# A two-layer decoder trunk on eight cores: the input laid out by column groups and loaded ahead of the weights, most of one embedding stage moved ahead of a down projection, and the last stage cut into smaller groups

## The chip, the cores and the metric

The kernel runs on the 8 cores of one Trainium2 chip (two dies of four cores). Each core computes one of the 8 prompt sequences and 16 of the 128 sample tokens; nothing is exchanged between cores. The metric is the device time of the slowest core in microseconds (us).

## The reference

Activations are 1024 wide, a prompt sequence has 2048 positions, there are 2 layers, and the hidden width of the feed-forward parts is 2816.

```
def trunk_layer(x, p, ...):
    x = x + 0.5 * rms_norm(swiglu(rms_norm(x, f1_pre), f1_wg, f1_wu, f1_wd), f1_post)
    h = rms_norm(x, m_pre);  z = h @ w_in
    # group A: short gated convolution; group B: chunked spatial gating; group C: Conformer convolution
    mix = concat(y_a, y_b, y_c) @ w_out
    x = x + rms_norm(mix, m_post)
    x = x + 0.5 * rms_norm(swiglu(rms_norm(x, f2_pre), f2_wg, f2_wu, f2_wd), f2_post)
    gate = sigmoid(rms_norm(x, e_pre) @ e_wg)
    x = x + rms_norm(gate * (p @ e_wp), e_post)
```

All of x (and the states) is an output, so the result of the last embedding of the last layer has to be stored.

## The kernel before

**Tiling.** x is held transposed in SBUF in float32: 128 partitions (part of the model width, 8 blocks k or m) by columns (positions). A core's 2048 + 16 columns are two halves: half 0 with 1040 columns in three groups of 512, 272 and 256 columns, half 1 with two groups of 512 (`GROUPS`, entries are first column, width, first position, prompt columns, sample columns). A matmul takes a 128x128 weight tile and one group's columns.

**Stages.** A stage is named by layer, kind and half. For each layer: U1 and D1 (up and down projection of the first feed-forward part), I and O (mixer in and out), U2 and D2, and P (the embedding: gate matmuls `Pg`, 8 per output block, and `Pp`, 2 per output block). The order in which TensorE does them is written out in `make_plan`: for layer 1 it is ... U2 half 0, D2 half 0, U2 half 1, D2 half 1, P half 0, P half 1. In layer 0 P half 0 stands between U2 half 1 and D2 half 1, and P half 1 inside layer 1. In a down projection the blocks m run outermost and the groups inside; in P of layer 1 the groups run outermost.

**Boundaries.** Behind each D, O and P stage, every group has a chain on the other engines: the sum of squares of the result (ScalarE `sq` or `sy2`, VectorE `fo`, one ones-matmul `ST`, or 8 ones-matmuls `SY` for P), then `LY` (ln and exp on ScalarE, in place in a PSUM bank), eight times `t` (VectorE, result times gain times norm) and `xa` (GpSimd, x += t; in the last P every second one on VectorE), then, unless the layer was the last, the squares of x (`xq` on ScalarE, `xf` on VectorE, `SX` on TensorE), `LX` (ln, exp) and eight `h` (VectorE, the normalised bf16 input of the next stage). At the very beginning the same second part runs as stage N on the x that comes in. In the last P a `store` (SyncE's DMA queue) follows each `xa`. TM (4), TB, SQY (2 each) and SQX (3) are buffers in turn.

**Queues.** Every engine works its list strictly in order. `arrange` makes the five lists with a model of times (`step_us`, and a DMA pipe in which a weight slot takes 3.3 us and lands 1.9 us later); it may look 3 steps ahead on TensorE and 14 on the other engines. `chain` and `boundary` lay down first times. Weights stream through a ring of 7 slots of 1 MB in HBM (512 KB as bf16 in SBUF), loaded from GpSimd's queue (step `W`), each issue waiting for the last reader of the slot's previous tenant. The embedding needs 4 slots EG, one EP and one PT (p) per copy; `eg_copy` says which copy a group reads.

**The head.** SyncE issues the four pieces of x for group 0 (2 blocks each, rows of 2 KB) with three small constant loads behind the first, waits for them, issues group 1 with the sample columns, and so on. GpSimd issues weights 0, 5 and 6 at once; weight 1 waits for the second piece of x, weight 2 for the fourth, weights 3 and 4 for groups 1 and 2. The x of half 1 is asked for behind the fourth `gmul` of group 0. U1 of half 0 does weights 0 to 3 for group 0, then for group 1, then for group 2, then the rest for all groups together.

The lines that the rows name: L1153 `Ug`/`Uu`, L1163 `D`, L1178 `SX`, L1185 `SY`, L1301 `Pg`, L1311 `Pp` (TensorE); L1324 table loads, L1345 `silu`, L1375/L1378 ln and exp, L1392/L1395 `xq`, L1476 `th`, L1482 `sy2` (ScalarE); L1561 `gmul`, L1589 `t`, L1594 `xa`, L1607 `xf`, L1614 `h`, L1744 `y2` (VectorE); L1823 weights, L1831 `xa`, L1839 `sy2` (GpSimd); L1878 stores, L1896 x (SyncE).

## Time and profile before

| | |
|---|---|
| median of 3 runs | 2635.29 us (2634.28 to 2635.32) |
| the profiled execution | 2635.72 us |
| its span, slowest core (7) | 2634.2 us |
| the eight cores' spans | 2624.2 to 2634.2 us |
| TensorE busy | 2503.1 us (95%) |
| VectorE, ScalarE, GpSimd busy | 1136.5, 1095.1, 692.7 us |
| DMA, mean | 79 GB/s |

All times below are of core 7 and count from the span's start. "Busy" of TensorE is wider than its pace, since the ends of pipelined matmuls are modelled: a matmul is listed with 379 ns where the next begins after 216 ns.

### The profile page before, as it was taken

Reading aid. Unit: us, or ns where it says so; the run is one execution under the profiler, and the core shown is the slowest. Engines: PE = TensorE matmul, PEld = TensorE weight load, DVE = VectorE, ACT = ScalarE, POOL = GpSimd, SP = SyncE. Lnnn points to the kernel's source line nnn. Section 1 sums busy time; section 2 is a strip of 40 time slices with the busy share of each in tenths; the row PEclk is TensorE's granted clock in tenths of the full one; section 3 lists DMA queues with packets and bytes.
Section 4 is the critical chain, followed back from the end, with each engine's and each line's share of the span. In section 5 each row is a group of like instructions: output and inputs, shape, how many; then the busy total and the mean of one; then the engine's idle time right before and its main releaser. Section 6 shows DMA issues by size and latency. Waiting matters only on the chain.

```text
span 2634.2 us, 45287 instructions; the slowest of 8 cores (2624.2 to 2634.2 us)
## 1 busy us (share of the span) xinstructions
PE 2503.1 (95%) x15301; PEld 1387.9 (53%) x15301; DVE 1136.5 (43%) x2369; ACT 1095.1 (42%) x1976; POOL 692.7 (26%) x883
## 2 busy tenths in 40 slices
PE   6899999988999999999999999998999999999985
PEld 3566544455446665445566554444554666644442
DVE  3421531276765215326432545116666621352167
ACT  4312521375764125325422543126585512441264
POOL 0000400165462003114300431005546300220054
PEclk9999999999999999999999999999999999999998
DMA  7543444423364444455354644443335544444413
GB/s 172 94 88 70 81 81 72 81 42 61 70 90 78 76 68 82 75 89 97 65 88 80 117 74 80 75 70 65 66 65 66 89 74 69 83 77 77 72 41 113
DMA packets 71168, 209.07 MB, mean 79 GB/s; under 512 B 12672, under 2 KB 18720, under 8 KB 70912
## 3 DMA queue, kind: packets, MB, share of 16 engines
q0 software_dynamic: 53872, 186.69, 42.5%
q1 hardware_dynamic: 17072, 19.49, 2.6%
q8 instruction: 129, 2.11, 0.3%
q14 instruction: 95, 0.78, 0.1%
HBM read 384.16 MB, written 9.63 MB: 149 GB/s over the span
## 4 chain that ended last, share of the span: by engine, by line
PE 83%; DVE 5%; ACT 4%; issue 4%; DMA 2%; POOL 2%; SPq 0%; DVEq 0%; ACTq 0%; POOLq 0%
PE PS L1153 46%; PE PS L1163 23%; PE PS L1291 3%; PE PS L1301 3%; ACT L1324 2%; DMA XS<-xT 2%; PE PS L1250 2%; PE PS L1202 1%; POOL XS L1831 1%; PE PS L1311 1%; PE PS L1224 1%; DVE TB L1589 1%; DVE HS L1614 1%; DVE STATS L1679 1%; PE PS L1242 0%
## 5 line engine op out<-in xcount | busy, mean ns | idle before, releaser
L1153 PE MATMUL PS<-HS,RING 128*128 128x512 bf16 (+2 forms) x7040 | 1245.0, 339 | 12.6 <-ACT TM L1345 9.1
L1153 PEld LDWEIGHTS PS<-HS,RING 128*128 128x128 bf16 x7040 | 689.9, 98 | 560.1 <-issue 24.7
L1163 PE MATMUL PS<-HID,RING 128*128 128x512 bf16 (+2 forms) x3520 | 617.0, 338 | 0.0
L1823 POOL DMA_DIRECT2D RING<-W x351 | 190.3, 543 | 1613.0 <-PE PS L1153 913.4
L1561 DVE TENSOR_TENSOR HID<-TM,PS 128x512 bf16<-128x512 f32 (+2 forms) x440 | 256.1, 583 | 686.4 <-PE PS L1153 675.1
L1345 ACT ACTIVATE TM<-PS 128x512 f32<-128x512 f32 (+2 forms) x440 | 225.1, 514 | 751.5 <-PE PS L1153 748.0
L1163 PEld LDWEIGHTS PS<-HID,RING 128*128 128x128 bf16 x3520 | 344.4, 98 | 269.7
L1831 POOL TENSOR_TENSOR XS<-XS,TB 128x512 f32<-128x512 f32 (+2 forms) x300 | 313.9, 1062 | 151.3 <-DVE TB L1589 148.1
L1572 DVE TENSOR_TENSOR PS<-SQY,PS 128x512 f32<-128x512 bf16 (+2 forms) x180 | 106.4, 591 | 421.8 <-ACT SQY L1356 421.0
L1356 ACT ACTIVATE SQY<-PS 128x512 bf16<-128x512 f32 (+2 forms) x210 | 107.9, 515 | 403.7 <-PE PS L1163 377.5
L1324 ACT ACT_TABLE_LOAD x166 | 213.0, 1283 | 4.0 <-PEq L860 1.1
L1614 DVE SCALAR_TENSOR_TENSOR HS<-XS,VECT,PS 128x512 bf16<-128x512 f32 (+2 forms) x320 | 188.1, 637 | 43.1 <-ACT PS L1378 42.1
L1395 ACT ACTIVATE SQX<-XS 128x512 bf16<-128x512 f32 (+2 forms) x283 | 147.0, 542 | 89.7 <-DVE PS L1607 39.8
L1202 PE MATMUL PS<-HS,RING 128*128 128x512 bf16 (+2 forms) x800 | 149.5, 341 | 11.5 <-DVE HID L1624 2.7
L1607 DVE TENSOR_TENSOR PS<-SQX,PS 128x512 f32<-128x512 bf16 (+2 forms) x222 | 131.5, 592 | 25.3 <-ACT SQX L1395 15.7
L1301 PE MATMUL PS<-HS,RING 128*128 128x512 bf16 (+2 forms) x640 | 126.9, 342 | 0.3 <-DVE HID L1744 0.3
L1202 PEld LDWEIGHTS PS<-HS,RING 128*128 128x128 bf16 x800 | 77.7, 98 | 80.6 <-issue 22.3
L1291 PE MATMUL PS<-HID,RING 128*128 128x512 bf16 (+2 forms) x640 | 116.2, 338 | 2.8 <-ACT HS L1363 2.4
L1301 PEld LDWEIGHTS PS<-HS,RING 128*128 128x128 bf16 x640 | 63.5, 99 | 51.2 <-issue 1.0
L1291 PEld LDWEIGHTS PS<-HID,RING 128*128 128x128 bf16 x640 | 61.5, 98 | 49.5 <-issue 4.5
L1242 PE MATMUL PS<-RING,HS 128*128 128x512 bf16 (+1 forms) x272 | 65.7, 385 | 13.4 <-ACT TM L1461 7.8
L1224 PE MATMUL PS<-HID,RING 64*64 64x512 bf16 (+2 forms) x1488 | 61.5, 313 | 8.8 <-DVE HID L1652 8.7
(122 smaller groups left out, 1517.8 us busy)
## 6 DMA issues: line engine op xcount, KB each, us to landing
RING<-W POOLq DMA_DIRECT2D x351, 512.0 KB, 6.0
XS<-xT SPq DMA_DIRECT2D x12, 512.0 KB, 13.2
yT<-XS SPq DMA_DIRECT2D x24, 256.0 KB, 2.6
XS<-xT SPq DMA_DIRECT2D x8, 256.0 KB, 8.5
yT<-XS SPq DMA_DIRECT2D x16, 128.0 KB, 1.9
RING<-pT POOLq DMA_DIRECT2D x2, 512.0 KB, 7.2
ccsh<-sc SPq DMA_DIRECT2D x2, 464.0 KB, 5.5
RING<-pT POOLq DMA_DIRECT2D x2, 384.0 KB, 5.5
```

Source lines behind the costliest of these rows:

```text
L1153: ins = mm(pbank(st, 0, n), wtile(l, (name, j), s, (0 if kind == "Ug" else 1024) + k * 128), Hk(s, g, k), start=k == 0, stop=k == KC - 1)
L1163: ins = mm(pbank(st, 0, n), wtile(l, (name, u // 16), s, (u % 16) * 128), HJ(s, g, j), start=j == 0, stop=j == JC - 1)
L1202: ins = mm(pbank(st, 0, n), wtile(l, key, s, o + k * 128), Hk(s, g, k), start=k == 0, stop=k == KC - 1)
L1291: ins = mm(pbank(st, 0, n), wtile(l, ("O", m // 2), s, (m % 2) * 1024 + k * 128), MIX(s, k, g), start=i == 0, stop=i == KC - 1)
L1301: ins = mm(pbank(st, 0, n), wtile(l, ("EG", m // 2), w, (m % 2) * 1024 + k * 128), Hk(s, g, k), start=k == 0, stop=k == KC - 1)
L1324: eng.preload_act_table_set(names[0])
L1345: eng.activation(out=TM[buf[st]][:, 0:n], in_=pbank(("Ug", ph, g, j), 0, n), func=AF.Silu).then_inc(inc, 1)
L1395: eng.activation(out=SQX[buf[st]][:, 0:n], in_=X(s, g, m), func=AF.Square).then_inc(inc, 1)
L1561: tt(out=HJ(s, g, j), in0=TM[buf["silu", ph, g, j]][:, 0:n], in1=pbank(("Uu", ph, g, j), 0, n), op=ALU.mult).then_inc(inc, 1)
L1614: stt(out=Hk(s, g, k), in0=X(s, g, k), scalar=gain_next(ph, k), in1=sbank(ph, g), op0=ALU.mult, op1=ALU.mult).then_inc(inc, 1)
L1823: eng.dma_start(out=dst[:, 0:SLOT], in_=Wd[l * NW + WPOS[key]]).then_inc(sem, 16)
L1831: eng.tensor_tensor(out=X(s, g, m), in0=X(s, g, m), in1=TB[buf["t", ph, g, m]][:, 0:n], op=ALU.add).then_inc(sem_of(st), 1)
```

## The change

1. **Layout.** x and y are in HBM as one array of 128 rows, group by group and block by block, so that a piece of x is one run per partition (4 KB for 512 columns) and the sample columns are part of group 1; XS in SBUF has the same layout. p is one array too. The three constant loads become one (the mask for the mixer stays apart), which stands behind the second piece of x. ScalarE waits for the constants only where it reads them.
2. **Order of the first loads.** Weight 0 waits for the second piece of x, weight 1 for the fourth, weight 2 for weight 0, weights 3 and 4 for groups 1 and 2 as before; x of group 1 waits for weight 0, of group 2 for weight 1. The plan has every weight behind the one before it, so weights 5 and 6 no longer stand in front.
3. **Down projections** run the last 2 blocks m (the last 4 in D2 of half 1 in layer 1) group by group.
4. **Embedding of layer 1.** Groups 0 and 1 of half 0 go ahead of D2 of half 1. Group 2 stays behind it, and with half 1 reads a second copy of the weights (7 loads more in place of 1; 6 more in all). Half 1 is a stage of its own, number 2 (`LAST`), with groups of 512, 256 and 256 columns.
5. **Statistics.** In D2 of half 1 in layer 1, group 1 sums the squares of x on TensorE (8 `SX`) in a bank of its own; every third `xa` of that stage is on VectorE. In layer 1, GpSimd has 2 of 8 `sy2` in place of 4.
6. **Planner.** TensorE's window is 14 steps, ones-matmuls come first among equals, a weight load is planned only when the one before it has landed, and the chain of D2 of half 1 in layer 1 has a higher rank.

```diff
@@ the plan
+GROUPS.append([(0, 512, 0, 512, 0), (512, 256, 512, 256, 0), (768, 256, 768, 256, 0)])
-        for m in range(KC):
-            for g, (c0, n, _, _, _) in enumerate(GROUPS[s]):
+        last = KC - (4 if (l, f, s) == (L - 1, "2", 1) else 2)
+        for g, m in [(g, m) for m in range(last) for g in G] + [(g, m) for g in G for m in range(last, KC)]:
...
-                dve = final and i % 2 == 1
+                dve = final and i % 2 == 1 or ph == (L - 1, "D2", 1) and i % 3 == 2
...
-        if l < L - 1:
-            embed(l, 0)
+        embed(l, 0, (0, 1, 2) if l < L - 1 else (0, 1))
         down(l, "2", 1)
-        if l == L - 1:
-            embed(l, 0)
-            embed(l, 1)
+    embed(L - 1, 0, (2,))
+    embed(L - 1, LAST, (0, 1, 2))
...
 def eg_copy(ph, g):
     l, name, s = ph
-    return 0 if l == L - 1 else 2 * s + (1 if g else 0)
+    if l == L - 1:
+        return (0, 0) if s == 0 and g < 2 else (1, 1)
+    return 2 * s + (1 if g else 0), s
 def sy_pool(ph, m):
-    return ph[0] == L - 1 and m % 2 == 1
+    return ph[0] == L - 1 and m % 4 == 3
@@ arrange
+    loads = [st for st in old["pool"] if st[0] == "W"]
+    for a, b in zip(loads, loads[1:]):
+        pending[b].append(a)
-                if len(window) >= (1 if e == "sp" else 3 if e == "pe" else 14):
+                if len(window) >= (1 if e == "sp" else 14):
@@ GpSimd's queue
-                elif i == 1:
-                    pool.wait_ge(("x", 0, 0, 1))
-                elif i == 2:
-                    pool.wait_ge(("x", 0, 0, 3))
-                elif i == 3:
-                    pool.wait_ge(("x", 0, 1, 3), ("xs",))
-                elif i == 4:
-                    pool.wait_ge(("x", 0, 2, 3))
+                elif i < 5:
+                    pool.wait_ge((("x", 0, 0, 1), ("x", 0, 0, 3), ("W", 0), ("x", 0, 1, 3), ("x", 0, 2, 3))[i])
@@ SyncE's queue
                 if s == 0 and g:
-                    sp.wait_ge(("x", 0, g - 1, 3))
+                    sp.wait_ge(("W", g - 1))
                 for kk in range(4):
-                    eng.dma_start(out=XS[s][:, 2 * kk:2 * kk + 2, c0:c0 + npr],
-                                  in_=xv[:, 2 * kk:2 * kk + 2, TT * s + t0:TT * s + t0 + npr]).then_inc(sems[f"d_x{s}{g}{kk}"], 16)
-                    if s == 0 and g == 0 and kk == 0:
-                        consts()
+                    o = 8 * c0 + 2 * kk * n
+                    eng.dma_start(out=XS[s][:, o:o + 2 * n], in_=xG[:, KC * NTS[0] * s + o:KC * NTS[0] * s + o + 2 * n]).then_inc(sems[f"d_x{s}{g}{kk}"], 16)
+                    if s == 0 and g == 0 and kk == 1:
+                        eng.dma_start(out=VECt[:], in_=VECd).then_inc(sems["d_consts"], 16)
```

## Rows read from the trace of the kernel before

**Rows 1.** The page's first part: busy time, share of the span, instructions.

```profile
PE 2503.1 (95%) x15301; PEld 1387.9 (53%) x15301; DVE 1136.5 (43%) x2369; ACT 1095.1 (42%) x1976; POOL 692.7 (26%) x883
```

**Rows 2.** Windows: length, then PE, PEld, DVE, ACT, POOL busy, clock, DMA, GB/s.

```profile
0.00:50.00 50.00, 25.67 (x86) 8.89 (x86) 12.09 (x30) 18.89 (x35) 4.09 (x11) 1.00 0.79 160
50.00:100.00 50.00, 40.30 (x270) 27.05 (x271) 25.10 (x47) 22.48 (x42) 3.17 (x6) 0.90 0.69 148
...
550.00:600.00 50.00, 41.02 (x265) 21.23 (x257) 33.42 (x133) 40.78 (x65) 29.48 (x38) 0.96 0.20 34
...
2512.30:2627.80 115.50, 82.85 (x443) 43.23 (x441) 91.64 (x147) 70.27 (x113) 60.17 (x58) 0.90 0.26 79
```

**Rows 3.** Timeline of the head: start, duration, engine, line, operation, idle before.

```profile
1.55 1.79 POOL L1823 DMA_DIRECT2D RING<-W  x3 [0.87 <-POOLq L860]
...
22.44 0.53 POOL L1823 DMA_DIRECT2D RING<-W  x1 [2.58 <-DMA XS<-xT]
...
26.27 12.43 PE L1153 MATMUL PS<-HS,RING 128*128 128x512 bf16 x32 [2.35 <-DVE HS L1614]
...
33.71 24.04 SPq L1896 DMA_DIRECT2D XS<-xT  x12
...
61.30 0.53 POOL L1823 DMA_DIRECT2D RING<-W  x1 [16.68 <-PE PS L1153]
...
77.03 1.15 ACT L1395 ACTIVATE SQX<-XS 128x512 bf16<-128x512 f32 x2 [7.27 <-DMA XS<-xT]
...
78.91 5.76 PE L1153 MATMUL PS<-HS,RING 128*128 128x512 bf16 x16 [4.46 <-ACT TM L1345]
...
100.95 105.96 PE L1153 MATMUL PS<-HS,RING 128*128 128x512 bf16 x720
```

**Rows 4.** DMA queues from 0 to 90 us: packets, MB, share of 16 engines.

```profile
q0 software_dynamic: 1728, 6.29, 41.9%
q1 hardware_dynamic: 6800, 8.54, 37.2%
```

**Rows 5.** Chain that ended last, in order of time: start, duration, what.

```profile
2436.10 75.99 PE PS L1163 x352
...
2525.22 1.73 PE PS L1301 x8
...
2621.60 0.74 DVE TB L1589
...
2624.21 0.74 DVE TB L1589
```

**Rows 6.** Timeline of one wait in layer 0's embedding, and of the tail.

```profile
1193.14 0.39 PE L1311 MATMUL PS<-RING 128*128 128x272 bf16 x2 [1.99 <-DVE SH L1744]
...
2547.38 2.06 DVE L1614 SCALAR_TENSOR_TENSOR HS<-XS,VECT,PS 128x512 bf16<-128x512 f32 x3 [0.96 <-ACT PS L1378]
...
2579.82 2.06 DVE L1614 SCALAR_TENSOR_TENSOR HS<-XS,VECT,PS 128x512 bf16<-128x512 f32 x3 [0.56 <-ACT PS L1378]
...
2607.46 0.59 PE L1311 MATMUL PS<-RING 128*128 128x512 bf16 x2
...
2627.01 0.69 DVE L1594 TENSOR_TENSOR XS<-XS,TB 128x512 f32<-128x512 f32 x1
```

**Rows 7.** VectorE from 2512 to 2628 us by shape: count, busy us, mean ns, idle.

```profile
L1594 DVE TENSOR_TENSOR XS<-XS,TB 128x512 f32<-128x512 f32 x12 | 12.1, 1008 | 0.9
L1614 DVE SCALAR_TENSOR_TENSOR HS<-XS,VECT,PS 128x512 bf16<-128x512 f32 x16 | 11.3, 740 | 1.5 <-ACT PS L1378 1.5
...
L1744 DVE SCALAR_TENSOR_TENSOR HID<-TM,PS 128x512 f32<-128x512 f32 x14 | 9.6, 684 | 1.9 <-ACT TM L1476 1.3 <-PE PS L1311 0.3
L1607 DVE TENSOR_TENSOR PS<-SQX,PS 128x512 f32<-128x512 bf16 x12 | 8.2, 687 | 0.4 <-ACT SQX L1395 0.4
...
L1589 DVE SCALAR_TENSOR_TENSOR TB<-HID,VECT,PS 128x256 f32<-128x256 f32 x8 | 3.6, 473 | 0.0
...
...
L1594 DVE TENSOR_TENSOR XS<-XS,TB 128x256 f32<-128x256 f32 x4 | 2.4, 604 | 0.1
```

More of the change, by code:

```diff
@@ L30, with half, part, apart @@
 NTS = [TT + NS, TT]
+LAST = 2
+GROUPS.append([(0, 512, 0, 512, 0), (512, 256, 512, 256, 0), (768, 256, 768, 256, 0)])
+NTS.append(TT)
+XG = KC * (2 * TT + NS)
+def half(s):
+    return min(s, 1)
+def part(s, g):
+    return (g, 0) if s < LAST else ((0, 0), (1, 0), (1, 256))[g]
+def apart(ph, g):
+    return ph == (L - 1, "D2", 1) and g == 1
+def pe_stat(ph, g):
+    return ph == (0, "N", 0) or ph == (L - 1, "D2", 1) and g == 1
 NSLOT = 7
@@ L400, in embed @@
             order = [(0, m) for m in range(KC)] + [(g, m) for m in range(KC) for g in (1, 2)]
+        elif s == 0 and len(groups) > 1:
+            order = [(g, m) for m in range(KC) for g in groups]
         else:
[L402 removed]
+            order = [(g, m) for g in groups for m in range(KC)]
         for g, m in order:
             n = GROUPS[s][g][1]
+            banks = (0, 1, 2) if tail else (0, 1, 2, 5, 6, 7) if s else (0, 1, 2, 3, 4)
             P.first.setdefault((ph, g), P.clock)
[L406 removed]
+            w, pc = eg_copy(ph, g)
             a, b = ("Pg", ph, g, m), ("Pp", ph, g, m)
[L408 to L409 removed]
+            P.weight(l, ("PT", half(s)), pc, b)
+            P.weight(l, ("EP", 0), pc, b)
             P.take(a, P.pick(banks), ("th", ph, g, m))
@@ L429, in embed @@
                 P.ready[ph, st[2]] = P.clock + 3.6
-        for g in range(len(GROUPS[s])):
+        for g in groups:
             P.idle_from[SBANK[s][g]] = P.clock + 80.0
@@ L464, in chain @@
             return out, max(xs)
-        one = init and ph[2] == 0
+        one = pe_stat(ph, g)
         lo = ts + 0.05
@@ L757, in arrange @@
                 pick = cand + (e,)
-        assert pick is not None, {e: x[:3] for e, x in left.items()}
+        assert pick is not None, {e: [(y, [z for z in pending[y] if z not in end and z not in landed]) for y in x[:3]] for e, x in left.items()}
         _, st, t, e = pick
```

207 lines of the change are left out of this document (108 added, 99 removed).

## The prediction

> **What bounds the kernel now.** First the page's busy times: TensorE is busy 2503.1 of 2634.2 us and no other engine is over 1136.5 [rows 1]. So a change pays only where TensorE stands still, or behind its last matmul. The windows in steps of 50 us then show where that is. In 36 of the 53 windows TensorE is busy for the whole 50.00 us; the gaps are in the first two (25.67 and 40.30 us), in the two mixers (the worst window of the first has 41.02), and from 2500 on [rows 2]. I read three stretches more closely.
>
> *The head.* The fourth piece of x for group 0 has landed at about 21.9 us: weight 2, which waits for it, is issued at 22.44. Its squares, `SX`, ln, exp and the first `h` take 4.3 us more, and the first U1 matmul is at 26.27 [rows 3]. Weights 0, 5 and 6 had been issued at 1.55 to 3.3 us, ahead of almost all of x. From 90 us of DMA, 41.9% or 37.7 us went into 12 weight loads, 3.1 us each, and 37.2% or 33.5 us into 8.54 MB of x and constants, 3.9 us per MB [rows 4]. Group 0 (2.1 MB) is 8.2 us and three weights are 9.4 us: with DMA at work from 2.3 us this gives 19.9, near the 21.9 seen. Later the x of half 1 (12 issues from 33.71 on, the last 8 of them for half 1 in the queue from about 50 us) shares the DMA engines with the weights from 61.30 on; ScalarE's list has squares of that x, and stands 7.27 us before the pair at 77.03, and TensorE stands 4.46 us for a `silu` behind them at 78.91 [rows 3]. At 100.95 exactly 7 of the 22 weights are done for all groups (720 of 1056 matmuls follow). At full pace a 512-column matmul takes 0.216 us (8 in 1.73, [rows 5]), so 7 weights are 7 x 16 x 1040/512 x 0.216 = 49.2 us of work, done in 74.7 us from 26.27 on. Of the 25.5 us lost, about 11 are the slow start (the first 32 matmuls are listed with 12.43 us, 0.39 each: they wait for `h` and are at half pace) and some waits for groups 1 and 2, and about 14.5 fall behind 62 us, where x of half 1 is in the way.
>
> *The tail.* D2 of half 1 ends at E = 2512.1 [rows 5]. P of both halves is then 88 matmuls per group set, 88 x 2064/512 x 0.216 = 76.8 us of work, but its last `Pp` ends at 2608.05 [rows 6], 95.9 us later: 19.1 us are waits and slow matmuls. From 2512.3 to the last `xa` VectorE is busy 91.64 and ScalarE 70.27 of 115.5 us [rows 2], where over the span they are at 43% and 42% [rows 1]. Behind the last matmul come 19.65 us until the last `xa` ends at 2627.70 [rows 6]: the last statistics, and most of two groups of `t` and `xa`, a pair of which takes 2.61 us (2621.60 to 2624.21, [rows 5]). Then 6.5 us of store and end.
>
> *The mixers* lose some 55 us in both layers together; the change touches them only through the order of the blocks.
>
> **The head, costed.** (1) Weights 0, 5, 6 no longer stand in front, so x of group 0 has the DMA engines to itself until its second piece has landed, at about 2.3 + 4.1 + 1 = 7.4 us; then weight 0 joins. The fourth piece lands at 2.3 + 8.2 plus what weight 0 takes of the share by then. Bounds: nothing of weight 0 gives 10.5, all of its 3.1 us and a receipt 1 us late 14.6. I take 12.7, near the middle, since the two interleave. With the 4.3 us behind it the first matmul is at 17.0 (14.8 to 18.9) instead of 26.27: **-9.3 us (-7.4 to -11.5)**. Weight 0, issued at 7.4, needs about 5.4 us and is there. The fewer issues (three small ones and the sample columns' 64 B rows gone) I count at nothing: they lie beside the transfers. Weight 1 is needed 8.8 us behind the first matmul, weight 2 at +14, weight 3 at +18; all x of half 0 and 7 weights are 16.7 + 21.7 us of DMA, so all have landed by about 42 us, when weight 6 is wanted 60 us and more in. Nothing here becomes late.
>
> The Trainium skill (DMA: Bandwidth & Descriptors, Specifications) puts the HBM limit of a core at about 358 GB/s, where the rows give 1 MB in 3.9 us, 256 GB/s. By the page group 0 would take 5.9 us and the first matmul come 2.3 us sooner; I stay with the rows, as all eight cores load at once.
>
> (2) x of half 1 is asked for behind the fourth `gmul`, which moves with the first matmul from 50 to about 41 us. Weight 7 is asked for when weight 0 is free, 61.30 - 26.27 = 35 us behind the first matmul, so at 52. Of the 16.4 us that x of half 1 needs, 11 now lie in the stretch before, which has no weights; it is complete at 57 to 61 us, 40 to 44 us behind the first matmul against about 58 before. So ScalarE should no longer stand for it, and most of the 14.5 us goes: nothing at the least, 14.5 at most; I take **-8**, a bit over half, because the list is made anew and squares may still stand in front of a `silu`.
>
> **The moved groups.** Groups 0 and 1 of half 0 are 88 x 784/512 x 0.216 = 29.1 us on TensorE wherever they stand. Their `th`, `y2`, `sy2`, `t`, `xa` and stores, 25 us of VectorE (with the rows of 256 columns for the narrower group, and its `y2` taken as a `t`: 8 x 0.684 and 8 x 0.47 for `y2`, 8 x 0.74 and 8 x 0.47 for `t`, 4 x 1.01 and 4 x 0.60 for `xa`, [rows 5, 7]), now lie beside D2 of half 1, where VectorE has only the squares' sums (16 x 0.69 us in 76). The same arrangement in layer 0 has one wait of 1.99 us at 1193.14 [rows 6] and I add 2. If that cover failed, 25 us of VectorE would fall between U2 and D2. The six loads for 29.1 us of work are one in 4.9 us against 3.1 us each; hidden.
>
> **The tail, costed.** Behind D2 stay 256 + 1024 columns: 88 x 1280/512 x 0.216 = 47.5 us, plus 8 `SX`, 1.5 us. What has to be ready when: group 0 of half 1 ends its D2 19 us before E (4 blocks x 22 x 0.216), and TensorE wants its `h` at E + 9.5. Its chain is `ST` 3.6, ln and exp with table 3, eight `t`/`xa` at 1.3 on GpSimd (10.4, a quarter on VectorE), squares and `LX` 6, so the first `h` is at E + 3 to E + 5 and the eighth 6 us later. Group 1 starts at E; its `t` for blocks 4 to 7 must be done before the first `y2` of half 1 can overwrite SH (`y2_after`), at E + 12: they come at about E + 11 to 14. Its `h` come at E + 22 to 28 and are wanted at E + 28.6. So each wait is close, none is large. The weights: the second copy's EG slots are freed 3.5 us apart in the last pass of D2 and the plan has each behind the landing of the one before, 5.8 us; EG 1 to 3 may be up to 4 us late. Together I take 8 us of waits on TensorE (3 to 15). Behind the last matmul only one group of 256 is left: `y2` to exp 2.8 us, then 4 pairs, each two `t` at 0.43 to 0.47 and a VectorE `xa` of 0.60 [rows 7], 1.5 us a pair: 9.2 us (8 to 12). Sum from E to the last `xa`: 47.5 + 1.5 + 8 + 9.2 = 66.2 us.
>
> A second way to the same number: VectorE was busy 91.64 of 115.5 us there [rows 2], 79%. Off come 25 (moved), about 10.7 (8 `t` at 0.74 and 7 `xf` at 0.69 of group 0 of half 1, now before E, [rows 7]) and 4.8 (7 `xf` of group 1, now on TensorE), on go 2 for two `xa`: 53 us; at the same density 67 us. So VectorE has hardly any slack here either. I keep 66.5. Before, the stretch was 115.6; with 29.1 + 2 moved ahead the tail gives 66.5 + 31.1 - 115.6 = **-18.0 us (-9 to -26)**.
>
> **The rest.** Blocks by group at the end of each down projection let group 0's chain start 4.8 us sooner and hold 3 ring slots some 10 us longer; 4 others run ahead, so no load is late. Moving `sy2` from GpSimd to ScalarE is in ScalarE's idle time except in the tail, where it is within the 8 us. Mixers: between +4 and -9, I take **-1**; the worst mixer window has ScalarE at 40.78 of 50 [rows 2], and one earlier chain does not take much from it.
>
> **Sum.** -9.3 - 8 - 18.0 - 1 = -36.3 us on the profiled execution of 2635.7 us (span 2634.2 and 1.5 around it): 2599.4. The median of the runs is 0.4 lower, so **2599 us**.
>
> **Rivals.**
> *A: the start alone.* The head gains its 9.3 us, but ScalarE still stands for x of half 1. For it: the wait is one of order in a list, not of bytes alone. Against: 7 us of a total of 16 move out of the way of the weights. 2607.
> *B: the tail is late on the second half.* SH, `h` or EG come late and cost 12 us more: 2611. For it: before, with low rank, the first `h` of groups 0 and 1 came 40 and 67.7 us behind the end of their D2 blocks [rows 6], where 23 and 22 are reckoned now; ScalarE and VectorE are close to full. Against: the next stage then lay 43 and 58 us of matmuls away, the chains had no rank, and half 0's work was mixed in.
> *C: the mixers gain too.* An earlier chain of D1 and the wider window shorten them by 5 us a layer: 2590.
> *D: slower.* Group 1's `h` remain as late as before. If the first comes at E + X, the end is X + 19 (two groups) + 5 (pace of `h`) + 9.2 behind E, and with the 31.1 moved ahead and 18.3 gained elsewhere the kernel is slower once X exceeds 69.6. Before it was 67.7, so it takes a chain a little slower than the old one: 2636 and above.
> *E: nothing moves*, if DMA in the head is bound by all cores together and the tail by VectorE at lower density: only with 15 us lost twice; in the "same" chance.
>
> **How the numbers follow.** Forecast 0.50 (own range 2589 to 2606), A 0.14, B 0.17, C 0.12, D and its neighbours 0.04, E 0.03. The range for 8 in 10 takes in A, most of B and C: 2584 to 2616. A measurement of this kernel tells about 0.2% (5 us) from no change. Faster by more than that 0.93, within 0.03, slower 0.04.
>
> **What would show it.** The first U1 matmul at 15 to 19 us; no wait of ScalarE over 2 us for x of half 1; 7 weights done by about 84 us instead of 100.95. P of groups 0 and 1 ahead of D2 with waits of about 2 us. From the end of D2 half 1 to the last `xa` 60 to 72 us, with 8 to 12 us behind the last `Pp`. Wrong would make it: a first `h` of half 1's group 1 later than E + 35, waits for EG over 4 us, or new gaps in windows that were full before, which would come from the changed planner.

## The result

The changed kernel takes **2622.6 us** (median of 5 runs) against 2635.29 before: a ratio of 0.9955 (0.9938 to 0.9972), so 12.7 us faster. The forecast was 36 us. The profiled execution took 2620.65 us, its slowest core (6) 2619.0. In some executions of every kernel one die runs at a lower clock: the two medians above include them, all ratios and the times of the experiments below do not. All rows of after are of core 6 unless another is named. In them U is L1186, D is L1196, `Pg` L1337, `Pp` L1347, `SX` L1213, `SY` L1220, `h` L1647, `t` L1622, `xa` L1627 and L1851, `y2` L1777, `sy2` L1515 and L1859.

The busy line of the page, against [rows 1], has TensorE 12 us lower and the others nearly unchanged:

```profile
PE 2491.4 (95%) x15148; PEld 1397.0 (53%) x15396; DVE 1141.3 (44%) x2386; ACT 1093.3 (42%) x1994; POOL 677.5 (26%) x877
```

Windows, against [rows 2]. The head has gained: 32.97 and 49.68 us busy where 25.67 and 40.30 were. The last row is the new stretch from the end of D2 of half 1 until two microseconds past the last `xa`: VectorE is busy for 60.10 of its 90 us, TensorE for 59.85, at a granted clock of 0.84.

```profile
core 6: us, PE busy (x) PEld busy (x) DVE busy (x) ACT busy (x) POOL busy (x), PEclk, DMA share, GB/s
0.00:50.00 50.00, 32.97 (x150) 15.22 (x152) 15.83 (x39) 24.16 (x45) 4.09 (x11) 1.00 0.91 190
50.00:100.00 50.00, 49.68 (x351) 34.67 (x356) 30.74 (x55) 25.19 (x46) 4.76 (x9) 1.00 0.76 151
...
2522.30:2612.30 90.00, 59.85 (x358) 36.29 (x360) 60.10 (x111) 51.67 (x94) 28.14 (x32) 0.84 0.29 81
```

The timeline of TensorE at its first matmul and at the start of D1 of half 0, against [rows 3] (start, duration, engine, line; in brackets the idle time before and what ended it):

```profile
17.16 5.19 PE L1186 MATMUL PS<-HS,RING 128*128 128x512 bf16 x8 [2.35 <-DVE HS L1647]
...
184.66 11.59 PE L1196 MATMUL PS<-HID,RING 128*128 128x512 bf16 x72
```

17.16 us was forecast as 17.0. GpSimd's issues of weights 0 and 1 show when the second and the fourth piece of x had landed, as they wait for them:

```profile
9.48 0.72 POOL L1843 DMA_DIRECT2D RING<-W  x1 [8.79 <-DMA XS<-xG]
13.21 0.54 POOL L1843 DMA_DIRECT2D RING<-W  x1 [3.01 <-DMA XS<-xG]
```

**All eight cores.** The table has the times at which a stage loads its first weight, from each core's trace. Every interval is taken on each core first, then the median over the cores; the last row is the difference of the medians. E is here the last weight load of D2 of half 1, and "last Pp" the last weight load of `Pp`. "D1 of 0" is in layer 0:

```
                      first U  D1 of 0  D1 of 1 to  D2 of 0 to  E to      last Pp  xa to  D2 of 0 to
                                        D2 of 0, l1 D2 of 1     last Pp   to xa    end    last xa
before                  26.7    197.9     499.6       230.3      98.4      20.0     6.5     424.5
after                   16.8    183.9     495.9       259.3      80.0       9.6     8.6     425.0
difference              -9.9    -14.0      -3.7       +29.0     -18.4     -10.4    +2.1      +0.5
```

The head gives 14.0 us, the mixer of layer 1 3.7, and **the tail nothing**: the moved block adds 29.0 us ahead of D2 of half 1, 18.4 + 10.4 come off behind it, and the sum is +0.5. The way from the last `xa` to the end grows by 2.1 us. The median core's span fell by 14.7 us, 2630.3 to 2615.6. Taken core by core, D1 of half 0 starts 9.4 to 22.6 us sooner, the mixer of layer 1 changes by +0.5 to -6.8 (its 3.7 is thin), the way from D2 of half 0 to the last `xa` by -0.6 to +3.1, and the span by -7.6 to -18.7.

**The head on core 7.** I had read the head on core 7 alone, the slowest. Two windows of the kernel before, those of cores 5 and 7:

```profile
core 5: us, PE busy (x) PEld busy (x) DVE busy (x) ACT busy (x) POOL busy (x), PEclk, DMA share, GB/s
50.00:100.00 50.00, 47.92 (x335) 32.67 (x334) 29.07 (x55) 29.12 (x53) 3.70 (x7) 0.97 0.79 169
```

```profile
core 7: us, PE busy (x) PEld busy (x) DVE busy (x) ACT busy (x) POOL busy (x), PEclk, DMA share, GB/s
50.00:100.00 50.00, 40.30 (x270) 27.05 (x271) 25.10 (x47) 22.48 (x42) 3.17 (x6) 0.90 0.69 148
```

The seven other cores have 46.07 to 48.95 here. ScalarE's waits for x between 25 and 120 us, on core 5 and then on core 7 (total, times, longest):

```profile
ACT SQX L1395 <- DMA XS<-xT: 6.6, 3, 4.2
```

```profile
ACT SQX L1395 <- DMA XS<-xT: 17.1, 6, 7.3
```

Core 7 began D1 at 206.75 us, core 5 at 199.61, and yet they ended 0.3 us apart (2634.2 and 2633.9). So in the one execution traced the stall that I priced was not common to the cores, and removing it on core 7 alone could not pay more than 0.3 us: the next core was right behind.

**The tail.** TensorE behind D2 of half 1, against the matmuls of 0.216 us each in [rows 5]:

```profile
2522.11 1.04 PE L1337 MATMUL PS<-HS,RING 128*128 128x256 bf16 x8
...
2532.16 0.37 PE L1220 MATMUL PS<-SQY,ONESB 128*128 128x256 bf16 x1 [2.76 <-ACT SQY L1515]
2534.21 1.66 PE L1213 MATMUL PS<-SQX,ONESB 128*128 128x512 bf16 x3 [1.68 <-ACT SQX L1428]
2536.33 0.59 PE L1347 MATMUL PS<-RING 128*128 128x256 bf16 x2 [0.46 <-DVE HID L1777]
2536.71 1.91 PE L1337 MATMUL PS<-HS,RING 128*128 128x256 bf16 x8
...
2544.81 1.46 PE L1337 MATMUL PS<-HS,RING 128*128 128x512 bf16 x6
```

The group of 256 columns lasts from 2522.1 to 2544.8, 22.7 us for 9.5 us of work. Only three of its eight `Pg` are done in the first 14 us; the fourth then runs at half pace, which is the lower of TensorE's two levels, 1.2 GHz (8 matmuls in 1.91 us where 1.04 is full pace). VectorE at the same time:

```profile
2528.32 0.75 DVE L1622 SCALAR_TENSOR_TENSOR TB<-SH,VECH,PS 128x512 f32<-128x512 f32 x1 [0.34 <-POOL XS L1851]
2529.17 0.76 DVE L1627 TENSOR_TENSOR XS<-XS,TB 128x512 f32<-128x512 f32 x1
2529.85 0.73 DVE L1622 SCALAR_TENSOR_TENSOR TB<-SH,VECH,PS 128x512 f32<-128x512 f32 x1
2530.51 5.34 DVE L1647 SCALAR_TENSOR_TENSOR HS<-XS,VECT,PS 128x512 bf16<-128x512 f32 x8
2535.78 0.41 DVE L1777 SCALAR_TENSOR_TENSOR HID<-TM,PS 128x256 f32<-128x256 f32 x1
```

The eight `h` of half 1's group 0 stand in one run of 5.34 us in front of a `y2` of 0.41 us. That `y2` would empty one of the three PSUM banks which this stage takes turns in (a bank holds the output of a `Pg` or `Pp` until ScalarE or VectorE has read it). The same comes again with group 1's `h`, 7 of them in front of the next `y2`, and TensorE stands 4.33 us:

```profile
2550.56 4.70 DVE L1647 SCALAR_TENSOR_TENSOR HS<-XS,VECT,PS 128x512 bf16<-128x512 f32 x7 [2.24 <-ACT PS L1413]
...
2556.00 0.74 PE L1347 MATMUL PS<-RING 128*128 128x512 bf16 x2 [4.33 <-DVE SH L1777]
```

TensorE's waits between 2521 and 2612 (total, times, longest):

```profile
PE PS L1347 <- DVE HID L1777: 6.5, 5, 2.7
PE PS L1347 <- DVE SH L1777: 4.3, 1, 4.3
PE PS L1220 <- ACT SQY L1515: 4.1, 3, 2.8
PE PS L1213 <- ACT SQX L1428: 1.7, 1, 1.7
```

All of that list is 20.7 us. Behind the last `Pp`, which ends at 2601.2, the last `xa` ends at 2610.4:

```profile
2608.80 0.86 DVE L1622 SCALAR_TENSOR_TENSOR TB<-HID,VECT,PS 128x256 f32<-128x256 f32 x2
2609.76 0.65 DVE L1627 TENSOR_TENSOR XS<-XS,TB 128x256 f32<-128x256 f32 x1
```

That is 9.2 us against 19.65 in [rows 6].

### The profile page after: what moved, and what is told of

It reads as the page before. It is cut to its first block, busy times and chain, and to the rows that moved or that the text cites. A ratio compares the mean times of both kernels' runs of the same rounds, so it can differ in the third digit from the quotient of the medians.

```text
span 2619.0 us, 45389 instructions; the slowest of 8 cores (2613.2 to 2619.0 us)
## 1 busy us (share of the span) xinstructions
PE 2491.4 (95%) x15148; PEld 1397.0 (53%) x15396; DVE 1141.3 (44%) x2386; ACT 1093.3 (42%) x1994; POOL 677.5 (26%) x877
## 4 chain that ended last, share of the span: by engine, by line
PE 85%; DVE 5%; issue 4%; ACT 4%; DMA 1%; POOL 1%; DVEq 0%; ACTq 0%; SPq 0%; another core or an unknown queue 0%; POOLq 0%
PE PS L1186 45%; PE PS L1196 23%; PE PS L1326 4%; PE PS L1337 4%; PE PS L1237 3%; PE PS L1285 2%; ACT L1360 1%; PE PS L1347 1%; PE PS L1277 1%; DMA XS<-xG 1%; DVE HS L1647 1%; PE PS L1259 1%; DVE TB L1622 1%; DVE HID L1685 0%; POOL XS L1851 0%
## 5 line engine op out<-in xcount | busy, mean ns | idle before, releaser
L1186 PE MATMUL PS<-HS,RING 128*128 128x512 bf16 (+2 forms) x6908 | 1232.9, 337 | 13.4 <-ACT TM L1380 3.2
L1186 PEld LDWEIGHTS PS<-HS,RING 128*128 128x128 bf16 x7040 | 688.5, 98 | 550.5 <-issue 14.5
L1196 PE MATMUL PS<-HID,RING 128*128 128x512 bf16 (+2 forms) x3465 | 615.4, 337 | 3.2
L1196 PEld LDWEIGHTS PS<-HID,RING 128*128 128x128 bf16 x3520 | 344.5, 98 | 269.6
L1851 POOL TENSOR_TENSOR XS<-XS,TB 128x512 f32<-128x512 f32 (+2 forms) x300 | 309.7, 1045 | 296.9 <-DVE TB L1622 289.3
L1647 DVE SCALAR_TENSOR_TENSOR HS<-XS,VECT,PS 128x512 bf16<-128x512 f32 (+2 forms) x320 | 187.5, 638 | 41.8 <-ACT PS L1413 41.0
L1237 PE MATMUL PS<-HS,RING 128*128 128x512 bf16 (+2 forms) x794 | 150.1, 343 | 13.5 <-DVE HID L1672 3.5
L1337 PE MATMUL PS<-HS,RING 128*128 128x512 bf16 (+2 forms) x696 | 131.4, 333 | 1.0 <-ACT SH L1398 0.3
L1337 PEld LDWEIGHTS PS<-HS,RING 128*128 128x128 bf16 x704 | 71.0, 101 | 47.9 <-issue 3.1
L1259 PE MATMUL PS<-HID,RING 64*64 64x512 bf16 (+2 forms) x1488 | 61.8, 311 | 13.0 <-DVE HID L1685 5.0
## 6 DMA issues: line engine op xcount, KB each, us to landing
XS<-xG SPq DMA_DIRECT2D x4, 272.0 KB, 10.4
```

The lines of the kernel that those rows point to most:

```text
L1186: ins = mm(pbank(st, 0, n), wtile(l, (name, j), s, (0 if kind == "Ug" else 1024) + k * 128), Hk(s, g, k), start=k == 0, stop=k == KC - 1)
L1196: ins = mm(pbank(st, 0, n), wtile(l, (name, u // 16), s, (u % 16) * 128), HJ(s, g, j), start=j == 0, stop=j == JC - 1)
L1237: ins = mm(pbank(st, 0, n), wtile(l, key, s, o + k * 128), Hk(s, g, k), start=k == 0, stop=k == KC - 1)
L1337: ins = mm(pbank(st, 0, n), wtile(l, ("EG", m // 2), w, (m % 2) * 1024 + k * 128), Hk(hs, hg, k, ho, ho + n), start=k == 0, stop=k == KC - 1)
L1647: stt(out=Hk(s, g, k), in0=X(s, g, k), scalar=gain_next(ph, k), in1=xbank(ph, g), op0=ALU.mult, op1=ALU.mult).then_inc(inc, 1)
L1851: eng.tensor_tensor(out=X(s, g, m), in0=X(s, g, m), in1=TB[buf["t", ph, g, m]][:, 0:n], op=ALU.add).then_inc(sem_of(st), 1)
```

## The experiments

The kernels of one group ran on one chip and are compared with runs of the kernel before there. The chip of the second group (e5 to e8) granted less clock (0.981 in the mean of the kernel before, 0.989 on the others) and the kernel before took 2656.7 us, so there the ratios count. "Stretch" is the last column of the table above, and all stretches and stages are medians over the cores. A table of all runs stands at the end of this section.

**e1, the tail undone, and the list's making too.** The main lines; the block order, the statistics and the rank of the tail are as before too, and are left out here.

```diff
-GROUPS.append([(0, 512, 0, 512, 0), (512, 256, 512, 256, 0), (768, 256, 768, 256, 0)])
+GROUPS.append([(0, 512, 0, 512, 0), (512, 512, 512, 512, 0)])
-        embed(l, 0, (0, 1, 2) if l < L - 1 else (0, 1))
+        if l < L - 1:
+            embed(l, 0, (0, 1, 2))
...
-                if len(window) >= (1 if e == "sp" else 14):
+                if len(window) >= (1 if e == "sp" else 3 if e == "pe" else 14):
-                key = (go, -1e9 if late == 0.5 else prio[e][st])
+                key = (go, prio[e][st])
```

> Head and layout of the change alone: the order of the last stages, the groups, the blocks of the down projections, the ranks, the share of GpSimd and TensorE's window are as before. In the changed kernel the first down projection begins 22.1 us sooner than before, but 22.1 us do not arrive at the end. Theory (the tail gives back): with the old tail the whole gain arrives, about 2635 - 21 = 2614 us (2611 to 2617), which is faster than the changed kernel. Rival (the head's gain is lost on the way, in the mixers or to the planner's new order): 2620 to 2624, as the changed kernel.

Measured 2625.3 us, 0.9953 (0.9929 to 0.9976): the rival, and a little more. The stretch is 423.5 us, about as in both kernels, and D1 of half 0 begins at 188.7, 4.8 us later than after. The 22.1 us that this expectation starts from are core 7's alone.

**e2, only the moved groups back.** The `embed` lines above, the choice of weight copies, and the squares of group 1 on VectorE as before.

> The changed kernel with all three groups of half 0 behind the last down projection again (one copy of the embedding's weights, the second half's results where they lay before, the squares of group 1 summed on VectorE as before); small groups, blocks by group, ranks and head stay. Theory (moving takes the cover away from half 1's chain, so that the waits on TensorE move and grow): half 0's 38.5 us of matmuls again lie ahead of half 1, the small last group still saves 8 to 10 us behind the last matmul, so 2604 to 2611 us. Rival (the move itself pays and small groups cost): 2625 or more.

2620.6 us, 0.9936 (0.9915 to 0.9958), stretch 423.1: neither the theory nor the rival. Undoing the move cost nothing, a little less than nothing even.

**e3, the last half in two groups of 512.** The first two lines of the diff of e1.

> The changed kernel with half 1's last stage in two groups of 512 instead of 512, 256 and 256. Theory (three banks and one block of lead, whatever the width): the waits in the last two groups shrink by some 5 to 8 us since a block of 512 columns is twice as long against the same blocks of ln, exp and table loads, but behind the last matmul come 5 to 6 us more: 2619 to 2626 us. Rival (small groups are what pays): 2630 or more. Other rival (small groups are what costs): under 2616.

2615.0 us, 0.9918 (0.9888 to 0.9948), stretch 419.4. I had expected it slower; this is the second rival, small groups cost. The end behind the last `Pp` is 15.2 us instead of 9.6, but E to the last `Pp` is 68.7 instead of 80.0.

**e4, more PSUM banks.**

```diff
-            banks = (0, 1, 2) if tail else ...
+            banks = ...
+                banks = (0, 1, 2, 5) if s == 0 or g == 0 else (0, 1, 2, 5, 6) if g == 1 else (0, 1, 2, 6, 7)
```

> The changed kernel with 4 or 5 PSUM banks in place of 3 for the gate and p products behind the last down projection (bank 5 added for group 2 of half 0 and for the first group of half 1, banks 5 and 6 for the second, 6 and 7 for the third). Nothing else differs, but the plan is made anew. Theory (each block takes two banks of three, so TensorE stands whenever ScalarE or VectorE is away for 3 to 5 us): most of the 20 us of waits and the slow matmuls behind them go, 2602 to 2612 us. Rival (VectorE's and ScalarE's order and load are the limit, not the banks): 2617 to 2624 us.

The plan is also told from when banks 5 and 6 are free; those lines are left out above. 2615.1 us, 0.9929 (0.9894 to 0.9964): between expectation and rival. The stretch is 416.5, 8.5 us shorter; E to the last `Pp` 70.5 instead of 80.0. TensorE's largest waits there on core 6, and its busy time:

```profile
PE PS L1344 <- ACT TM L1516: 4.2, 3, 1.6
PE PS L1354 <- DVE HID L1784: 2.6, 1, 2.6
PE PS L1354 <- DVE SH L1784: 2.2, 1, 2.2
...
2517.50:2588.00 70.50, 57.08 (x362) 36.65 (x360) 51.89 (x93) 46.21 (x89) 23.83 (x26) 0.91 0.30 79
```

The idle time is 13.4 us where the changed kernel has 19.6 (below). So more banks took off about a third of it, and what is left is still mostly banks, now those that ScalarE has to empty (`th`) as well.

**e5, the old head with the new tail.**

```diff
-                elif i < 5:
-                    pool.wait_ge((("x", 0, 0, 1), ("x", 0, 0, 3), ("W", 0), ("x", 0, 1, 3), ("x", 0, 2, 3))[i])
+                elif 0 < i < 5:
+                    pool.wait_ge((("x", 0, 0, 1), ("x", 0, 0, 1), ("x", 0, 0, 3), ("x", 0, 1, 3), ("x", 0, 2, 3))[i])
-        pending[b].append(a)
+        pass
@@ SyncE's queue
-                    sp.wait_ge(("W", g - 1))
+                    sp.wait_ge(("x", 0, g - 1, 3))
```

> The changed kernel with the old order of loads at the start (weights 0, 5 and 6 issued first, the others without the chain), and nothing else changed. Over the eight cores the profile of the changed kernel begins D1 of half 0 14 us earlier than the one before on the median core (22 us on core 7 alone, the one I had read), and the stretch from the last up projection to the last xa is as long as before. So theory: the head is the whole gain. Then D1 of half 0 begins at 196 to 200 us on the median core and the time is 2634 to 2638, no faster than the kernel before. Rival (the tail does give a part, hidden by differences between cores): 2620 to 2628.

1.0028 (1.0005 to 1.0051): no faster than before, even a little slower, and D1 begins at 195.4. The layout, the list and the new tail together are worth nothing without the new order of loads. But this doesn't show that the head is the whole gain. The ratio is 0.007 to 0.010 above that of the changed kernel, 19 to 26 us, while D1 begins only 10 to 12 us later. The edit also lets every load of the whole list be planned before the one ahead of it has landed; the rest was lost behind the head, and where is open.

**e6, the old way of TensorE's list.** The last four lines of the diff of e1.

> The changed kernel with the old way of making TensorE's list: a window of 3 steps in place of 14, and statistics matmuls without their precedence. In the run with the tail undone these were undone too, and its D1 of half 0 began at 188.7 us on the median core where the other kernels with the new head have 183.1 to 184.4. Theory (the list made the difference: with the old one ScalarE again has squares of half 1's x in front of its silu): 188 to 190 us there, and a time of 2626 to 2632. Rival (it was the tail's other edits acting back through the planner's costs): 183 to 185 us there and 2620 to 2624.

1.0031 (1.0012 to 1.0049), the slowest with the new head, and slower than both theories. D1 begins at 186.3, between the two; but D1 of half 1 to D2 of half 0 in layer 1 takes 507.6 us where the three others on this chip have 500.4 to 501.7, and the stretch is 432.0 against 426.9 in e8. So with the new tail the old list costs more in the mixer and the tail than in the head. With the old tail it does not: in e1 that mixer takes 497.9 us, in e10 496.8.

**e7, banks and big groups.**

> Two edits that each helped, together: four to five PSUM banks for the last stages in place of three, and the last half in two groups of 512 columns in place of 512, 256, 256. From the end of the last down projection to the last Pp the median core took 79.4 us in the changed kernel, 69.7 with the banks, 68.9 with the big groups. Theory (both shorten the same wait, TensorE standing for a bank that VectorE has not emptied): 65 to 69 us here with 15.3 behind the last Pp, and a time of 2610 to 2615, no better than the banks alone by more than 4 us. Rival (two different waits): 58 to 62 us, 2603 to 2608.

0.9936 (0.9911 to 0.9960). E to the last `Pp` 63.6 us, just under the theory's 65 to 69, though on the chip with less clock: the two overlap in good part, and a part adds.

**e8, without the rank.**

```diff
-... else 15.0 if st[1] == (L - 1, "D2", 1) else 0.0)
+... else 0.0)
```

> The changed kernel without the rank of 15 us that puts the chain of D2 of half 1 ahead on VectorE, ScalarE and GpSimd. In the changed kernel TensorE works on the last group of half 0 from 2522.1 to 2544.8, 22.7 us for 9.5 us of work, and stands for y2 (a bank not emptied) there. Theory (the rank puts these y2 behind t and xa of the chain, and this costs more than the chain gains): the stage of the last group of half 0 gets shorter by 5 us or more and the time is 2612 to 2619. Rival (the rank is needed, h of group 1 comes later): 2626 to 2634.

0.9964 (0.9951 to 0.9976), within the error of the whole change. Not the theory, and at best the lower edge of the rival (2626 us are a ratio of 0.9965): with the new tail the rank neither costs nor gives what a measurement shows.

**e9, the changed kernel again.**

> The changed kernel once more, as the measure for the three beside it on the same chip. Its ratio to the kernel before was 0.9955 (0.9938 to 0.9972). Theory and rival alike: 0.993 to 0.998. Were it below 0.990, the runs on other chips could not be compared by their ratios.

2621.5 us, 0.9930 (0.9900 to 0.9959), as expected; stretch 424.7.

**e10, head and list alone, the tail as it was.** The diff of e1 without its last four lines.

> The new head and the new way of making TensorE's list (window 14, statistics first), with everything of the tail undone: no moved groups, big groups, no rank, blocks in the old order. Undoing the tail and the list together gave 0.9953. Theory (head and list are the gain, the tail gives nothing): D1 of half 0 at 183 to 185 us on the median core, the stretch from the last up projection of half 0 to the last xa as long as before (423 us), and a ratio to the kernel before of 0.992 to 0.995, no worse than the whole change. Rival (the new list is what costs in the tail or needs the new tail): 0.997 to 1.001.

2614.7 us, 0.9897 (0.9848 to 0.9946): 7 us less than the whole change beside it, and below both the theory and the rival. The stretch is 415.8 us, not as long as before. From e1 to e10 only the list's making differs, and with it D1 begins 4.8 us sooner (188.7 to 183.9), E to the last `Pp` falls from 97.4 to 94.0 and the rest from 20.0 to 15.6. TensorE's waits in e10, E to the last `Pp` (core 3), and the busy times there:

```profile
PE PS L1348 <- DVE HID L1778: 7.3, 6, 2.3
PE PS L1348 <- DVE SH L1778: 1.6, 2, 1.4
PE PS L1348 <- ACT TM L1510: 1.5, 1, 1.5
...
2485.10:2579.10 94.00, 82.62 (x443) 43.33 (x442) 77.90 (x131) 67.59 (x109) 53.61 (x52) 0.96 0.23 69
```

The clock is 0.96 where the changed kernel has 0.87 (from 2522.30 to 2601.20, below).

**e11, e7 again on the chip of e9.**

> Banks and big groups together again, on one chip with the changed kernel. Its end of the last down projection to the last Pp was 64.0 us on the median core against 79.4 in the changed kernel, and 15.5 instead of 9.5 us follow behind it, so it should be 9 us ahead. Theory (the banks are what the tail lacked): a ratio to the kernel before 0.003 to 0.005 below that of the changed kernel. Rival (what the tail gives is lost among the cores): within 0.001 of it.

2611.9 us, 0.9887 (0.9840 to 0.9935), 0.0043 below e9, as the theory had it; its stretch is 10.0 us shorter. The banks and the larger groups together bring the kernel to where e10 is with the old tail (414.7 and 415.8 us). Core 0, E to the last `Pp`, waits and busy times:

```profile
PE PS L1344 <- ACT TM L1516: 2.7, 2, 1.5
PE PS L1354 <- DVE SH L1784: 2.2, 1, 2.2
PE PS L1344 <- DVE HID L1784: 1.7, 1, 1.7
...
2516.90:2578.90 62.00, 53.34 (x274) 26.74 (x273) 44.96 (x75) 40.69 (x71) 19.57 (x21) 0.94 0.29 68
```

and of the changed kernel, core 6, beside it:

```profile
2522.30:2601.20 78.90, 59.29 (x356) 36.10 (x358) 53.85 (x98) 49.48 (x91) 24.64 (x27) 0.87 0.29 80
```

The work is the same 88 x 1280 columns. The waits fell to 8.4 us (with the smaller ones of that list), and TensorE's busy time fell too, by 6 us, at a clock of 0.94 for 0.87: fewer stops, and less time at the lower level behind them. Counted from start to start, about 4.9 of the 6 us are matmuls at half pace; the rest goes mostly with the modelled ends, one for each stop.

**e12, and half the squares on GpSimd.** `m % 2 == 1` for `m % 4 == 3` in `sy_pool`.

> The same with every second square of y2 back on GpSimd in the last layer instead of every fourth. With more banks the largest waits of TensorE in the tail are for th, 4.2 us in three places: ScalarE has not emptied a bank. Theory (ScalarE is next in line, and its squares stand in front of th): 2 to 4 us less from the end of the last down projection to the last Pp than in the kernel beside it, 60 to 63 us. Rival (GpSimd is slower per square and the statistics come later): 64 to 68 us, and a ratio 0.001 to 0.002 higher.

2612.1 us, 0.9890 (0.9848 to 0.9932); E to the last `Pp` 61.8 us, 2.0 less than e11, as the theory had it, at its lower edge. In the time it can't be told from e11. These two have the lowest ratios of all, though not clear of e10's.

**e13 to e16, one edit of the tail at a time** on top of e10. e13 has the move (with its second copy of weights, and the squares of group 1 summed on TensorE), e14 the small groups, e15 the rank and the block order of the down projections, e16 is e13 with the banks of e4.

> New head, new list, old tail, and of the tail's edits only the one that moves groups 0 and 1 of half 0 ahead of the last down projection. The measure is the stretch from the start of D2 of half 0 in layer 1 to the last xa on the median core: 424.3 and 424.8 us in the changed kernel, 423.3 before, 415.7 with head and list alone. Theory (the small groups cost, not the move; the move takes work of VectorE out of the tail): 411 to 416 us, 2605 to 2615. Rival (the move costs, as the tail is then left with only one group of other work to stand behind the chain of half 1): 419 to 425 us, 2618 to 2624.

Stretch 426.6, 10.8 us more than e10: the rival, and more than it said. 2623.4 us, 0.9942 (0.9894 to 0.9989). The waits on core 6 between 2522 and 2604:

```profile
PE PS L1213 <- ACT SQX L1428: 5.3, 3, 3.5
PE PS L1347 <- DVE SH L1777: 4.4, 2, 2.4
PE PS L1220 <- POOL SQY L1859: 4.2, 2, 2.2
```

The chain of half 1 is late here: the first `h` of its groups 0 and 1 come 25.0 and 43.6 us behind the end of D2 on this core, where the changed kernel has 8.2 and 28.3.

> New head, new list, old tail, and of the tail's edits only the last half in groups of 512, 256 and 256 columns. Theory (more and smaller blocks through three banks: TensorE waits longer in front of the last Pp than the end gains; all edits but this one gave 419.7 us, 4.6 less than all): 419 to 423 us from the start of D2 of half 0 to the last xa, of it 10 us behind the last Pp instead of 15.6. Rival (small groups cost nothing by themselves): 410 to 416 us.

Stretch 420.1, 4.3 more than e10, with 10.3 us behind the last `Pp`: the theory. 2615.7 us, 0.9894 (0.9827 to 0.9962). On core 1 TensorE stands 16.7 us between E and the last `Pp`, 10.7 of them in 8 waits for a `y2` on VectorE; e10 above stands 11.4, with 7.3 in 6 such waits.

> New head, new list, old tail, and of the tail's edits only the rank of 15 us for the chain of half 1's D2 and the down projections' last blocks by group. Theory (the old tail has so much other work that an early chain is of no use): 415 to 418 us from the start of D2 of half 0 to the last xa. Rival (the rank puts the chain's t and xa in front of the y2 that empty TensorE's banks, and this costs): 419 to 423 us.

Stretch 419.7, 3.9 more: the rival, at its lower edge. 2617.8 us, 0.9899 (0.9820 to 0.9978). On core 0 TensorE stands 15.2 us there, 9.8 of them in 8 waits for such a `y2`.

> e13 with more PSUM banks for the last stages (four and five in place of three). In the changed kernel the banks were worth 8.7 us of this stretch, in the one with big groups 5 us. Theory (banks that VectorE has not emptied are what TensorE waits for there too): 3 to 6 us less than e13 in the stretch, 407 to 412 us, and 2602 to 2610 us in all, the fastest so far. Rival (without the rank TensorE waits for h of half 1, not for banks): within 1.5 us of e13.

Stretch 422.4, 4.2 less than e13 as the theory had it, but from 426.6 and not from 413, so its 407 to 412 was missed. 2619.6 us, 0.9919 (0.9886 to 0.9952).

All runs, medians over the cores (us; worked out as the table above):

```
                         D1 of 0  E to last Pp  to last xa  stretch   ratio to before
before                    197.9       98.4        20.0       424.5
after                     183.9       80.0         9.6       425.0    0.9955
e1  old tail, old list    188.7       97.4        20.0       423.5    0.9953
e2  no move               183.1      106.6        10.1       423.1    0.9936
e3  big groups            183.7       68.7        15.2       419.4    0.9918
e4  banks                 184.4       70.5        10.5       416.5    0.9929
e5  old head              195.4       79.6         9.9       430.0    1.0028  (lower clock)
e6  old list              186.3       81.8         9.5       432.0    1.0031  (lower clock)
e7  banks, big groups     185.0       63.6        15.4       419.0    0.9936  (lower clock)
e8  no rank               185.3       78.3         9.6       426.9    0.9964  (lower clock)
e9  after again           184.3       79.7         9.6       424.7    0.9930
e10 head and list alone   183.9       94.0        15.6       415.8    0.9897
e11 banks, big groups     184.3       63.8        15.4       414.7    0.9887
e12 the same, squares     184.6       61.8        15.4       412.8    0.9890
e13 e10 + move            183.3       76.1        15.2       426.6    0.9942
e14 e10 + small groups    182.6      103.8        10.3       420.1    0.9894
e15 e10 + order, rank     183.1       98.1        15.2       419.7    0.9899
e16 e13 + banks           182.0       70.2        17.0       422.4    0.9919
```

A ratio's interval is 0.001 to 0.008 to either side, so differences of a few microseconds between kernels rest on the stretch, and on the spans only where they are large. The median stretch repeats within 0.3 us (after 425.0, e9 424.7); the single cores of one kernel lie 1 to 5 us apart in it (415.7 to 417.8 in e10, 419.1 to 421.5 in e14, 419.1 to 423.0 in e15, 413.7 to 418.8 in e4). Each kernel has one trace.

## Why the prediction was wrong, point by point

1. **First matmul** (-9.3): held, 17.16 us on core 6 for 17.0, -9.9 on the median core. That the number is so near is in part luck: the second piece of x had landed at 9.4 us and not at 7.4, the fourth at about 13.2 and not at 12.7, and the 4.3 us behind it were about 4.0. DMA moved 190 GB/s in the first 50 us, so the slower of the two prices, the one of the rows, was the nearer one. The Trainium skill (DMA: Bandwidth & Descriptors, Specifications) has some 358 GB/s as the limit of a core; by an estimate from it the first matmul would have come at 14.7, and it did not.

2. **x of half 1** (-8): -4.1 on the median core. The mechanism is there: in the changed kernel ScalarE waits at most 2.4 us at a time for x of half 1 on any core (over the 2 us that I had allowed on two of them), TensorE no longer stands behind it, and the first 336 weight loads, seven weights' worth, are through at 75.3 to 79.6 us, where I had said 84. The size was off since the 14.5 us were core 7's own: there ScalarE waited 17.1 us for x, on the others 3.5 to 7.8, with one core without such a wait among the longest listed. Core 7 did gain 13 us beyond the first matmul's 9.6 (D1 of half 0 at 184.0 for 206.6), but core 5 was 0.3 us behind it in the old kernel without having that loss. A stall that only one core of eight shows is worth no more than the distance to the next slowest core.

3. **Moved groups** (+29.1 ahead, +2 waits): +29.0 and no waits to speak of. Nor did TensorE wait for the weights of the second copy (EG), for which up to 4 us were allowed.

4. **The tail** (-18.0): **this is the step that failed**, +0.5 to the last `xa`. Of its terms, 47.5 + 1.5 of work stand, and 9.2 behind the last `Pp` was measured to the tenth. What failed is "together I take 8 us of waits on TensorE (3 to 15)". On core 6 the way from E = 2522.3 to the last `Pp` at 2601.2 is 78.9 us: 59.3 busy for 49.0 us of work, and 19.6 idle. 29.9 us stand where 8 stood. Of the 10.3 us of busy time over the work, 6.7 are about 60 matmuls that begin at half pace, counted from start to start; the rest goes mostly with the modelled ends, one for each stop. Two causes were left out of the sum:
   - *The banks.* I checked whether SH, `h` and the EG slots come in time, and never asked how long TensorE's own output banks stay full. The first `h` of group 0 came at E + 8.2 (forecast E + 3 to 5) and of group 1 at E + 28.3, when wanted: the second half was not late, rival B's reason. But each `Pg` and `Pp` takes one of three banks, and VectorE, with `xf`, `t` and eight `h` in one run, leaves them full. The experiments show it: a fourth and fifth bank alone take 8.5 us off (e4), 4.2 with the move alone (e16). So 8.5 of the 21.9 us that the term was short by are shown to be banks; most of the rest are waits that e4 still has, 13.4 us idle, and the slow matmuls behind them. The Trainium skill (Perfetto Trace Analysis, Matmuls) has independent groups of matmuls rotate through different PSUM banks, so that the emptying of one lies beside the next. e4 agrees: with three banks to go round it did not always, with four or five it did for 8.5 us more.
   - *The clock.* A stop is paid for twice. From E to the last `Pp` the granted clock is 0.87, before it was 0.96 over 2512.30 to 2608.05, and the blocks behind long stops ran at half pace (8 matmuls of 256 columns in 1.91 us).

   The second way to the same number, VectorE's density of 79%, failed with it. Against the 53 us reckoned 60.10 were found (three of group 0's seven `xf` and one sum of squares came behind E, some 2.9 us; another 2.9 us are the narrow groups themselves, which the reckoning had at nothing: 16 `y2` of 0.418 us for 8 of 0.684, and 16 `t` of 0.473 for 8 of 0.737; the last 1.3 are open), and the density came out as 60.10 of 88.1, 68%. A density of a stage with 77 us of matmuls to lie beside was carried to one with 49.

   Nor was the tail's old length a fair base: with the new list alone it falls from 423.5 to 415.8 (e1, e10). Measured against that, the new tail costs 9 us. Three of its parts cost by themselves 10.8 (move), 4.3 (small groups) and 3.9 (order and rank); the fourth, the new shares of `sy2` and `xa`, was not tried alone. They do not add: with order and rank in place, the move and the new shares together are free (e3 419.4, e15 419.7). What the move costs without them is rival D's mechanism in small: the first `h` of half 1 come 25.0 and 43.6 us behind D2 in place of 8.2 and 28.3 (e13), and only one group of other work is left to lie beside. What the small groups and the rank cost is for the larger part waits for a bank again: those for a `y2` grow from 7.3 us to 10.7 and 9.8, of idle times of 11.4, 16.7 and 15.2 (e10, e14, e15; one core each).

5. **The rest** (-1): the mixer of layer 1 gave 3.7 and that of layer 0 1.5, but 1.9 were lost between D2 of half 0 there and D1 of half 0 in layer 1; the way from the last `xa` to the end took 2.1 more. I know no reason for that. SyncE's last wait, for TensorE's sequencer, is 6.5 us where it was 3.8.

The sum on the median core: -9.9 - 4.1 - 3.7 + 0.5 + 2.1, with +0.6 between D1 of half 0 in layer 0 and D1 of half 1 in layer 1, is -14.5, and its span fell by 14.7. The 12.7 us of the runs are the slowest core's, which varies from run to run (2619.0 to 2625.8 us among four of the repeats).

No rival had this. A (2607) leaves out only x of half 1 and keeps the tail's 18 us. B (2611) has waits in the tail, but 12 us of them and for `h`, SH or EG. E names the tail's VectorE at lower density, and was given 0.03. All have the head's size from core 7.

What stays open: whether the waits for `y2` are all that the small groups and the rank cost on top of e10; where e5 and e6 lose what they lose behind the head; why the end grew by 2.1 us; and what the banks would give with the old tail, which was not tried.

## What to carry to other kernels

Count the output banks as a resource in the sum: so many blocks in flight, each held from its first matmul to the end of the operation that empties it, and what stands in front of that operation on its engine. Moving TensorE's work out of a stage takes away the cover of the other engines' chains, and shortens the stage only if these have slack without it: here 29.0 us moved ahead brought 18.4 back in front of the last `Pp`, and the 10.4 behind it come with the smaller last group (e2, without the move, has 10.1 us left there, e13, with the move alone, 15.2). Read a stall on all cores before pricing it, and undo a compound change in parts: here the head with TensorE's list was worth more than the whole (a stretch of 415.8 us for 425.0).

## What the runs showed of the hardware

- One chip of those used granted 0.981 of the clock in the mean over whole executions of the kernel before instead of 0.989, and this kernel took 2656.7 us on it instead of 2635 (0.8% more). Times of different chips are therefore compared here by their ratios.
- In the same stage, with matmuls over the same 1280 columns (in groups of 256 or of 512), TensorE was busy 59.29 us at a granted clock of 0.87 (19.6 us idle) and 53.34 us at 0.94 (8.7 us idle): of 16.9 us between the two, 10.9 are waits and 6.0 busy time, 4.9 of it matmuls at half pace.
- The cores of one execution differ in this too. In e4 core 1 has 13.5 us idle from E to the last `Pp` and core 3 14.1, yet they take 68.0 and 73.2 us: TensorE is busy 54.49 us at a granted clock of 0.95 on the one and 59.12 at 0.88 on the other.
